# Unit 0 among the own tiles, and the window softmax inside the levels, in a hybrid RWKV-7 and attention layer on eight cores

## Chip, cores and metric
One Trainium2 chip, one program on all 8 of its cores, which share no data. The metric is the device time in microseconds of the slowest core.

## What is computed
One layer for 1024 frames of width 1024, all in float32. Every sub-layer is RMS-normed and modulated by a conditioning vector. The first has two head groups over one projection, the second is a gated convolution FFN.

```
h = modulate(rms_norm(x), sh1, sc1);  proj = h @ w_in
attention: q, k normed per head; per chunk of 64 frames the keys of this chunk and the last
  s = q k^T / 8;  m = max(s, sink);  pe = exp(s - m);  probs = pe / (sum pe + exp(sink - m));  o = probs v
RWKV-7: state = state * w + (state a) b + v k^T;  y = state r     (8 heads of 64, one state each)
x += g1 * concat(rwkv, attention) @ w_out
x += g2 * conv_ffn(modulate(rms_norm(x), sh2, sc2))
```

## The kernel before
Each core makes 128 output frames. The recurrence needs all earlier frames, so each core runs it over a frame of 1024 that ends with its own 128; attention, gates and FFN it does for its own frames alone (plus a halo of 2, and the 256 keys of the window).

The program is written by engine, in order, by hand; engines meet on counting semaphores. `wait_ge` waits, `need` waits unless the count is 0. The order of each engine's queue is fixed, so a wait holds all that stands behind it.

Stages: (1) modulation and nine tiles of the projection for the whole frame (`pre_block`). (2) The eleven **own tiles** (`own_tile`, NOWN): 0 is k, 1 is v (256 columns), 2 to 5 are q (130 columns), 6 (G_TILE) the gate's low rank, 7 to 10 (R_TILE on) r of the four head pairs (132 columns). ScalarE and VectorE take them out of PSUM (`own_copy`, `own_mix`). SyncE loads the weights into `wring`, two tiles a load, and each later load waits until `own_mm` has counted the tiles whose place it takes. (3) The attention: squares and per-head norms of q and k (`asq`, `asd`), GpSimd's rearranged q (`stg`), three chunks of scores (`s_qk`), their maximum, exponentials, division (`normed`), transposes (`p_turn`), product with v (`o_mm`), and the copy into `mix` (`attended`). (4) The recurrence in chunks, in eight **units** (head pair j, half of the frame): unit `it` is j = it // 2, par = it % 2. For a unit VectorE, ScalarE and GpSimd make decays (`cs`, `pb`, `pinv`), `km`, `kk`, `t2` and the products `kb`, `ar`, `khb` (`scaled`); TensorE makes `am_mm` (four banks), VectorE `within` cuts from them Lm, Km and Tr; `turn` transposes v, ar and khb through bank 7 and ScalarE's `turned` copies them to `nat`; `lt_mm` turns Lm. Then the inverse of I + L is built: `first_blocks` and five **levels** (NLEV), each `double(lev, 0)` and `double(lev, 1)`, between which VectorE's `joint` makes Pm and ScalarE's `rt_evac` copies. In the next unit `miss` and `fix` polish it, and `w_mm` makes wd. In the levels of unit it the chain of the states of unit it-1 runs (`u_mm`, `s_mm`, `state`), and in between stand the preparations of unit it+1 (`kk_sum`, `kk_norm`, `decays`, `k_scaled`, `kk_unit`) and `lora_split`. (5) Output projection, FFN of 22 tiles with weights streamed by SyncE through ten slots.

The order around the change, before. TensorE: own tiles 0 to 5, four `lora`, tile 6, the q and k square sums, v turned, `kk_sum(0)`, tiles 7, 8, scores 0, 1, tile 9, scores 2, tile 10 (lines 1216 to 1253), then in unit 0 `am_mm`, behind a wait for all three score copies, the three `p_turn`, `lt_mm(0)`, the three `o_mm`, four turns with `lt_mm(1)`, and `first_blocks`, which waits for `o_ev`. ScalarE: all six `own_copy`, the square, the sigmoids, `squares(0)`, log and exp of q and k, `kk_norm(0)`, `decays(0)`, the exponentials of three chunks. VectorE: the score loop of lines 797 to 816 with `kk_unit(0)` in it, then `within` with `normed` between (lines 911 to 935), `attended`, `squares_low(1)`, the clearing of `sh`, then the preparations of unit 1 and the levels. GpSimd: `stg`, `scaled(0)` (lines 1083 to 1087), then for each unit the identity added to Tr, in unit 0 the clearing of Pm behind `o_ev`, the identity taken from Lm (line 1102), `scaled(it + 1)`, and the even half of vu.

## Time and profile before
| | us |
|---|---|
| median of 3 runs (range) | 626.84 (626.48 to 628.09) |
| profiled execution, its time | 626.78 |
| its span, slowest core (6) | 625.0 |
| cores 0 to 3, spans; mean granted clock | 605.1 to 610.0; 0.99 |
| cores 4 to 7, spans; mean granted clock | 621.3 to 625.0; 0.95 to 0.96 |
| TensorE, VectorE, ScalarE, GpSimd busy, core 6 | 577.3, 422.9, 299.1, 179.3 |

The profile is of one execution. Times are microseconds from the first instruction of core 6. Between the dies the spans differ because of the granted clock in the last 140 us (0.99 on core 0, 0.83 on core 4 in 485 to 625 us), which is the FFN and lies behind all that is changed. PE is TensorE's matmul row, PEld its weight loads, DVE VectorE, ACT ScalarE, POOL GpSimd, SPq SyncE's DMA queue. Line 1117 is the matmul helper, so its rows are told apart by their tiles.

### The profile page before, as it was taken

How to read it: one execution, taken by the hardware profiler on the slowest of the kernel's cores; microseconds unless marked ns; L12 is line 12 of the kernel's file. 1: busy time of each engine (PE TensorE's matmuls, PEld its weight loads, DVE VectorE, ACT ScalarE, POOL GpSimd, SP SyncE). 2: the span in 40 equal slices, each digit the busy share in tenths (PEclk: the TensorE clock that was granted, in tenths of full speed). 3: DMA queues.
4: the chain of work that ended last, by engine and by line, in shares of the span. 5: the costliest groups of instructions: out<-in, count | busy, mean ns of one | idle time of the engine just before them, and what ended most of it. 6: DMA issues, size and time to landing. Idle time of an engine off the chain costs nothing.

```text
span 625.0 us, 10891 instructions; the slowest of 8 cores (605.1 to 625.0 us)
## 1 busy us (share of the span) xinstructions
PE 577.3 (92%) x4183; PEld 500.5 (80%) x4183; DVE 422.9 (68%) x842; ACT 299.1 (48%) x539; POOL 179.3 (29%) x140
## 2 busy tenths in 40 slices
PE   0799999999858999999999999999998899999996
PEld 0588888889746788878887888888877899999995
DVE  1899878764597666956695857873531557777775
ACT  4566212123745765767467665734421633333332
POOL 0301213110146443423434151612000163443441
PEclk9999999999968999999999999999999988888887
DMA  8996789754200010000100010002041799999100
GB/s 237 346 341 208 201 276 323 253 192 173 98 1 0 10 69 2 0 11 9 60 2 2 1 68 3 1 2 102 2 148 55 245 335 341 344 347 353 55 2 34
DMA packets 16546, 82.03 MB, mean 131 GB/s; under 512 B 1648, under 2 KB 2416, under 8 KB 13680
## 3 DMA queue, kind: packets, MB, share of 16 engines
q1 hardware_dynamic: 16496, 81.34, 38.7%
q8 instruction: 34, 0.56, 0.4%
q14 instruction: 16, 0.13, 0.1%
HBM read 80.81 MB, written 0.52 MB: 130 GB/s over the span
## 4 chain that ended last, share of the span: by engine, by line
PE 78%; DVE 9%; ACT 4%; DMA 3%; SPq 2%; issue 2%; DVEq 0%; ACTq 0%
PE ps L1117 75%; DMA adas<-adaw 3%; PE ps L1199 2%; DVE sh L844 1%; PE ps L1390 1%; DVE Lm L896 1%; DVE Tr L899 1%; SPq L264 1%; DVE km L736 1%; DVE Km L897 1%; SPq L276 1%; ACT L563 1%; DVE XR L851 1%; ACT XR L470 1%; SPq L258 0%
## 5 line engine op out<-in xcount | busy, mean ns | idle before, releaser
L1117 PEld LDWEIGHTS ps<-h,slot 128*128 128x128 f32 x704 | 96.0, 217 | 3.5 <-issue 1.7
L1117 PE MATMUL ps<-h,slot 128*128 128x130 f32 x704 | 96.4, 304 | 1.5 <-DVE h L1002 1.5
L1111 POOL TENSOR_TENSOR dlo<-slot,dhi 128x1024 fp32r<-128x1024 f32 x22 | 52.0, 2366 | 133.5 <-ACT dhi L603 133.5
L650 DVE SCALAR_TENSOR_TENSOR junk<-adat,cond 128x1024 f32<-128x1024 f32 x40 | 65.0, 1624 | 13.8 <-DMA adat<-adaw 11.6
L844 DVE SCALAR_TENSOR_TENSOR sh<-sh,pend,ps 64x64 f32<-64x64 f32 x128 | 35.7, 279 | 41.4 <-PE ps L1117 39.3
L470 ACT ACTIVATE XR<-ps 128x512 fp32r<-128x512 f32 x80 | 47.6, 597 | 33.1 <-PE ps L1117 32.6
L882 DVE TENSOR_TENSOR Pm<-ps,con 128x256 fp32r<-128x256 f32 x80 | 33.3, 422 | 37.7 <-PE ps L1117 36.7
L1117 PE MATMUL ps<-XR,Pm 128*128 128x256 f32 x320 | 55.2, 295 | 0.0
L1093 POOL TENSOR_TENSOR Tr<-Tr,con 128x256 fp32r<-128x256 f32 x32 | 23.4, 731 | 106.5 <-DVE Tr L899 106.5
L1046 POOL TENSOR_TENSOR wlo<-wraw,whi 128x1024 fp32r<-128x1024 f32 x9 | 22.8, 2539 | 97.5 <-ACT whi L348 97.5
L1030 DVE TENSOR_TENSOR alo<-gu,ahi 128x128 fp32r<-128x128 f32 x22 | 45.4, 2063 | 0.8
L608 ACT ACTIVATE gu<-ps,vec 128x128 f32<-128x128 f32 x44 | 17.8, 454 | 57.6 <-PE ps L1117 57.6
L1117 PE MATMUL ps<-HI,whi 128*128 128x512 f32 x144 | 44.9, 392 | 0.0
L1117 PE MATMUL ps<-LO,whi 128*128 128x512 f32 x144 | 44.4, 390 | 0.0
L1117 PE MATMUL ps<-HI,wlo 128*128 128x512 f32 x144 | 44.4, 389 | 0.0
L1117 PEld LDWEIGHTS ps<-XR,Pm 128*128 128x128 f32 x320 | 43.0, 190 | 1.6 <-issue 1.6
L1117 PE MATMUL ps<-Pm,XR 128*128 128x128 f32 x256 | 41.1, 283 | 2.3 <-ACT XR L470 1.5
L1117 PEld LDWEIGHTS ps<-Pm,XR 128*128 128x128 f32 x256 | 33.6, 191 | 8.0 <-issue 5.4
L1018 DVE SCALAR_TENSOR_TENSOR gu<-ps,vec,gu 128x128 f32<-128x128 f32 x44 | 15.3, 347 | 32.3 <-ACT gu L608 32.3
L461 ACT ACTIVATE vu<-ps 64x128 f32<-64x128 f32 x64 | 17.5, 273 | 40.4 <-PE ps L1117 38.9
L348 ACT ACTIVATE whi<-wraw 128x1024 fp32r<-128x1024 f32 x9 | 9.4, 1057 | 50.1 <-DMA wraw<-wpre 50.1
L1117 PEld LDWEIGHTS ps<-HI,wlo 128*128 128x128 f32 x144 | 27.0, 188 | 5.7
(237 smaller groups left out, 1298.5 us busy)
## 6 DMA issues: line engine op xcount, KB each, us to landing
slot<-wffn SPq DMA_DIRECT2D x22, 1536.0 KB, 20.4
adat<-adaw SPq DMA_DIRECT2D x40, 512.0 KB, 7.2
wring<-wown SPq DMA_DIRECT2D x5, 1024.0 KB, 6.9
wraw<-wpre SPq DMA_DIRECT2D x9, 512.0 KB, 6.2
X<-xF SPq DMA_DIRECT2D x4, 1024.0 KB, 12.5
adas<-adaw SPq DMA_DIRECT2D x8, 512.0 KB, 14.8
wo<-wout SPq DMA_DIRECT2D x4, 1024.0 KB, 4.9
con<-consts SPq DMA_DIRECT2D x1, 736.0 KB, 13.0
```

Source lines behind the costliest of these rows:

```text
L461: act.activation(vu[ip % 2][HALVES[1], c, :], ps[HALVES[1], 6, 0:P], ACT.Copy).then_inc(sem("u"), 1)
L470: act.activation(Rt[:, G4[g], :], pairs(g)[:, :, 1, :], ACT.Copy).then_inc(sem("rt"), 1)
L608: act.activation(gu[:, 2 * (f % 2) + p, :], ps[:, f % 4, p * TOK + HALO:(p + 1) * TOK], ACT.Identity, bias=vec[:, c + 3:c + 4], scale=vec[ ...
L650: dve.scalar_tensor_tensor(out=junk[:, :], in0=adat[:, n % 4, :], scalar=1.0, in1=cond[:, :], op0=ALU.mult, op1=ALU.mult, accum_out=mod[:, ...
L844: dve.scalar_tensor_tensor(out=sh[d, c + 1, d], in0=sh[d, c, d], scalar=pend[ip % 3][d, c:c + 1], in1=ps[d, 6, 2 * P + d.start:2 * P + d.s ...
L882: dve.tensor_tensor(firsts(Pm[lev][:, G4[g], :], lev), firsts(quad(4 + g), lev), firsts(bc(cm(C_LEV + lev), 4), lev), ALU.mult).then_inc(s ...
L1018: step(dve.scalar_tensor_tensor(out=g, in0=u[:, 1:OWN + 1], scalar=vec[:, c + 1:c + 2], in1=g, op0=ALU.mult, op1=ALU.add))
L1030: dve.tensor_tensor(alo[:, f % 3, :], gu[:, 2 * (f % 2), :], ahi[:, f % 3, :].bitcast(F32), ALU.subtract).then_inc(sem("act_made"), 1)
L1046: pool.tensor_tensor(wlo[n % 3][:, :], wraw[n % 3][:, :], whi[n % 3][:, :].bitcast(F32), ALU.subtract).then_inc(sem("wlo_made"), 1)
L1093: pool.tensor_tensor(Tr[par][:, qs, :], Tr[par][:, qs, :].bitcast(F32), bc(ident, 2), ALU.add).then_inc(sem("t0"), 1)
L1111: pool.tensor_tensor(dlo[:, f % 4, :], slots[f % RING][:, 2 * D:], dhi[:, f % 4, :].bitcast(F32), ALU.subtract).then_inc(sem("dlo"), 1)
L1117: return pe.matmul(dst, lhsT, rhs, start=start, stop=stop, skip_group_check=True)
```

## The change
Own tiles are made in the order 0, 1, 2, 3, 6, 4, 5, 7, 8, 9, 10 (`OWN_ORDER`, `own_made`), with the loras behind tile 3. `squares`, `decays`, `kk_norm`, `kk_unit` and `scaled` of unit 0 come ahead of the norms of q and k, and `am_mm` and `within` of unit 0 ahead of tiles 9 and 10 and of the scores. The scores stand behind them in other banks (`S_PLACE`). Maximum, exponentials, division, `p_turn`, `o_mm` and `attended` are dealt out over the levels of units 0 and 1, chunk 2's last steps over the start of unit 2. The exponentials are written over the scores (`pe_` is gone), `pt` has one buffer, and `sb_s`, `pt`, `vna`, `sm` get other places. In unit 0 the turns alternate with `lt_mm(1)` and `first_blocks`. `k_scaled(1)`, `lora_split(1)`, `kk_unit(1)` and the clearing of `sh` move into unit 0's levels. On GpSimd the identity is taken from Lm behind `scaled(it + 1)` in every unit.

```diff
@@ banks, places @@
-        S_BANK = (4, 0, 2)
-        P_BANK = (6, 4, 5)
+        OWN_ORDER = (0, 1, 2, 3, 6, 4, 5, 7, 8, 9, 10)
+        S_PLACE = ((4, 0), (6, 0), (4, 2 * P))
+        P_BANK = (6, 7, 7)
@@ scalar @@
-            for m in range(G_TILE):
+            squares(0)
+            for m in range(4):
                 own_copy(m)
...
             for n in range(4):
                 lora_out(n // 2, n % 2, bank=n)
-            squares(0)
             own_mix(G_TILE)
...
             act.preload_act_table_set(LOGS)
+            decays(0)
+            own_copy(4)
+            kk_norm(0, bank=2)
+            own_copy(5)
+            act.wait_ge(sem("pads"), 3)
+            act.wait_ge(sem("own_copied"), G_TILE)
+            act.activation(asq[:, :], aqk[:, :], ACT.Square).then_inc(sem("qsq"), 1)
+            own_mix(R_TILE)
             act.wait_ge(sem("qn_mm"), 1)
...
+                if it == 1:
+                    exps(1, 0)
                 if begin:
                     l_turned(0)
                     turned(it, 0)
+                if it == 0:
+                    l_turned(1)
...
                 rt_evac(it, 0, 0)
-                turned(it, 3)
+                if it == 0:
+                    turned(0, 2)
+                if it:
+                    turned(it, 3)
                 rt_evac(it, 0, 1)
+                if it == 0:
+                    turned(0, 3)
...
                 for lev in range(NLEV):
+                    if it == 0 and lev == 1:
+                        exps(0, 1)
                     for g in range(2 if lev < NLEV - 1 else 0):
                         rt_evac(it, lev + 1, g)
+                    if (it, lev) in ((0, 3), (1, 2), (1, 4)):
+                        probs_turned(it + (lev == 4))
...
+                    if it == 0 and lev == 0:
+                        exps(0, 0)
+                    if it == 1 and lev < 3:
+                        exps(1 + (lev > 0), (1, 0, 1)[lev])
@@ vector @@
             lora_split(0)
+            squares_low(0)
             decay_sum(0)
             k_scaled(0)
             own_mix(G_TILE)
-            squares_low(0)
+            kk_unit(0)
+            own_mix(R_TILE)
...
+                if it == 2:
+                    attended(2)
...
                 if it == 0:
+                    own_mix(R_TILE + 3)
                     for e in range(QCH):
-                        attended(e)
+                        scores(e)
                     squares_low(1)
-                    dve.wait_ge(sem("ada_used"), NADA - KT)
-                    step(dve.memset(sh[:, :, :], 0.0))
-                    done()
+                    maxima(0)
...
                     chain_s(pi, lev)
+                    if (it, lev) == (1, 3):
+                        normed(2)
                     if lev < NLEV - 1:
                         joint(lev + 1, 1)
                     else:
                         inverse(it, 0)
                         inverse(it, 1)
-                    if nxt and lev == 0:
+                    if it == 0 and lev == 0:
+                        k_scaled(1)
+                    if it == 0 and lev == 1:
+                        lora_split(1)
+                    if it == 0 and lev in (3, 4):
+                        maxima(lev - 2)
+                    if (it, lev) in ((0, 2), (1, 1)):
+                        normed(it)
+                    if (it, lev) in ((0, 4), (1, 3)):
+                        attended(it)
+                    if nxt and lev == (0 if it else 1):
                         kk_unit(it + 1)
+                    if it == 0 and lev == 4:
+                        dve.wait_ge(sem("ada_used"), NADA - KT)
+                        step(dve.memset(sh[:, :, :], 0.0))
+                        done()
@@ gpsimd @@
+            scaled(0)
             pool.wait_ge(sem("qn"), 2)
             for e in range(QCH):
                 pool.tensor_copy(stg[:, e, :].rearrange("p (t s) -> p t s", s=CH), qs[:, :, e * CH:(e + 1) * CH]).then_inc(sem("staged"), 1)
-            scaled(0)
...
-                    pool.wait_ge(sem("o_ev"), QCH)
+                    pool.wait_ge(sem("s_qk"), QCH)
...
-                pool.wait_ge(sem("lt_mm"), it * 2 + 2)
-                pool.tensor_tensor(Lm[:, :, :], Lm[:, :, :], bc(ident, NQ), ALU.subtract).then_inc(sem("xs"), 1)
                 pool.wait_ge(sem("nat"), (it + 1) * NCP)
                 if it + 1 < NU:
                     scaled(it + 1)
+                pool.wait_ge(sem("lt_mm"), it * 2 + 2)
+                pool.tensor_tensor(Lm[:, :, :], Lm[:, :, :], bc(ident, NQ), ALU.subtract).then_inc(sem("xs"), 1)
@@ tensor @@
-            for m in range(G_TILE):
+            for m in range(4):
                 own_tile(m)
...
             own_tile(G_TILE)
+            own_tile(4)
+            pe.wait_ge(sem("lora_ev"), 4)
+            kk_sum(0, bank=2)
+            own_tile(5)
+            own_tile(R_TILE)
             pe.wait_ge(sem("qsq"), 1)
...
+                if e == 1:
+                    pe.wait_ge(sem("own_mixed"), NOWN - G_TILE)
+                if e == 2:
+                    pe.wait_ge(sem("s_ev"), 1)
...
+                if e == 1:
+                    pe.wait_ge(sem("aro"), 2)
+                need(pe, "o_ev", e)
...
+                    pe.wait_ge(sem("o_ev"), 1)
...
-                        pe.wait_ge(sem("s_ev"), QCH)
+                        pe.wait_ge(sem("nrm"), 1)
+                        pe.wait_ge(sem("vn"), 1)
...
+                if it == 2:
+                    o_mm(2)
...
                 if it == 0:
-                    pe.wait_ge(sem("own_mixed"), NOWN - G_TILE)
-                    for e in range(QCH):
-                        p_turn(e)
-                if it == 0:
+                    own_tile(R_TILE + 2)
+                    own_tile(R_TILE + 3)
+                    s_qk(0)
+                    s_qk(1)
                     lt_mm(0)
-                    for e in range(QCH):
-                        o_mm(e)
+                    s_qk(2)
+                    pe.wait_ge(sem("s_ev"), QCH)
                 if begin:
                     need(pe, "nrm", it + 2 if it and nxt else 0)
                     turn(it, 0)
...
+                if it == 0:
+                    lt_mm(1)
                 if begin:
                     turn(it, 1)
...
                 first_blocks(0)
-                turn(it, 3)
+                turn(it, 3 if it else 2)
                 first_blocks(1)
+                if it == 0:
+                    turn(0, 3)
...
                 for lev in range(NLEV):
                     double(lev, 0)
                     chain_s(pi, lev)
+                    if (it, lev) == (1, 3):
+                        o_mm(1)
+                    if (it, lev) == (1, 4):
+                        p_turn(2)
                     double(lev, 1)
                     rows_of_pair(lev)
+                    if (it, lev) in ((0, 3), (1, 2)):
+                        p_turn(it)
+                    if (it, lev) == (0, 4):
+                        o_mm(0)
                     chain_u(pi, 1 + lev)
```

## Rows read from the trace of the kernel before
**Rows 1.** The page, part 4: the chain that ended last, shares of the span.
```profile
PE 78%; DVE 9%; ACT 4%; DMA 3%; SPq 2%; issue 2%; DVEq 0%; ACTq 0%
```

**Rows 2.** Windows of core 6: window, its us, then busy us (instructions), PEclk, DMA.
```profile
142.00:174.00 32.00, 30.13 (x221) 26.62 (x219) 17.20 (x32) 18.50 (x37) 4.41 (x8) 1.00 0.34 117
174.00:198.00 24.00, 14.87 (x96) 11.16 (x96) 20.97 (x44) 10.85 (x31) 13.88 (x14) 0.64 0.00 1
198.00:212.00 14.00, 12.53 (x89) 10.64 (x89) 9.51 (x20) 11.06 (x20) 7.46 (x8) 1.00 0.03 11
226.00:243.00 17.00, 16.73 (x142) 14.78 (x141) 8.76 (x24) 9.71 (x19) 7.29 (x7) 1.00 0.18 63
```

**Rows 3.** TensorE's timeline: start, us, engine, line, out<-in, count, [idle before <-releaser].
```profile
142.67 14.21 PE L1117 MATMUL ps<-X,wring 128*128 128x256 f32 x96
...
159.85 1.88 PE L1117 MATMUL ps<-asq,blk_r 128*128 128x512 f32 x4
...
177.92 1.99 PE L1117 MATMUL ps<-kb,ar 64*64 64x128 f32 x32 [3.86 <-DVE sb_s L799]
...
182.27 1.08 PE L1260 MATMUL ps<-con,pe__109 128*128 128x128 f32 x4 [2.36 <-DVE pe__109 L823]
...
187.43 3.00 PE L1117 MATMUL ps<-pt,vna 128*64 128x256 f32 x12
...
198.21 0.50 PE L1117 MATMUL ps<-khi,blk_r 128*128 128x512 f32 x1
...
216.21 0.67 PE L1117 MATMUL ps<-kb,ar 64*64 64x128 f32 x16 [0.18 <-ACT Tr L493]
...
260.64 0.66 PE L1117 MATMUL ps<-Pm,XR 128*128 128x128 f32 x4 [0.43 <-DVE Pm L882]
```

**Rows 4.** DMA issues from 149 to 151 us: size and us to landing.
```profile
wring<-wown SPq DMA_DIRECT2D x1, 1024.0 KB, 5.6
```

**Rows 5.** ScalarE's timeline, 158 to 192 us.
```profile
158.25 0.67 ACT L379 ACTIVATE sg<-ps,vec 128x512 f32<-128x512 f32 x1
...
158.82 0.68 ACT L379 ACTIVATE aa<-ps,vec 128x512 f32<-128x512 f32 x1
...
162.71 1.28 ACT L434 ACT_TABLE_LOAD   x1
...
165.15 1.06 ACT L437 ACTIVATE asd<-asd 128x1024 f32<-128x1024 f32 x1
...
171.21 0.40 ACT L448 ACTIVATE pe__109<-sb_s,sm 128x128 f32<-128x128 f32 x1 [2.21 <-DVE sm L812]
...
191.06 0.69 ACT L407 ACTIVATE nat<-ps,vec 128x512 f32<-128x512 f32 x1 [1.31 <-PE ps L1199]
```

**Rows 6.** VectorE's timeline, 169 to 291 us.
```profile
169.30 0.68 DVE L799 COPY sb_s<-ps 128x512 f32<-128x512 f32 x1
...
173.82 0.69 DVE L806 TENSOR_REDUCE sm<-sb_s 128x4 f32<-128x512 f32 x1
...
179.28 0.42 DVE L896 TENSOR_TENSOR Lm<-ps,con 128x256 f32<-128x256 f32 x1
...
191.70 1.02 DVE L943 MEMSET sh<- 128x1152 f32 x1 [0.19 <-issue]
...
256.39 2.67 DVE L736 TENSOR_SCALAR km<-aa,vec,omka 128x512 f32<-128x512 f32 x1
...
290.95 0.55 DVE L736 TENSOR_SCALAR km<-aa,vec,omka 128x512 f32<-128x512 f32 x1
```

**Rows 7.** GpSimd's timeline, first product of scaled(0) and Lm minus identity.
```profile
168.76 1.27 POOL L1067 TENSOR_TENSOR kb<-km,pinv 128x512 f32<-128x512 f32 x1
...
256.40 2.38 POOL L1102 TENSOR_TENSOR Lm<-Lm,con 128x1024 f32<-128x1024 f32 x1 [1.18 <-PE ps L1390]
```

**Rows 8.** The chain in order of time: start, us, what.
```profile
190.44 0.60 PE ps L1199 x4
...
202.00 2.09 PE ps L1117 x16
```

More of the change, by code:

```diff
@@ L920, in _ @@
                     within(0)
-                if it == 0:
-                    own_mix(R_TILE + 3)
-                    normed(0)
                 chain_s(it - 2, 6)
@@ L927, in _ @@
                 if it == 0:
-                    normed(1)
+                    own_mix(R_TILE + 2)
                 if end:
@@ L1478, in _ @@
                     need(pe, "aro", 2 * (it // 2))
+                    need(pe, "o_ev", QCH if it > 1 else 0)
                     kk_sum(it + 1)
@@ L1518, in _ @@
                     w_mm(2)
-                if begin:
+                if begin and it:
                     lt_mm(1)
```

95 lines of the change are left out of this document (36 added, 59 removed).

## The prediction
> **What bounds the kernel now.** I read the chain of waits first: 78% of it is TensorE [rows 1], so elsewhere the time is TensorE's. Then the stages of core 6 [rows 2]. In its ring of own tiles (142 to 174 us) TensorE is busy 30.13 of 32 us; in the levels of unit 1 (226 to 243) 16.73 of 17. Between them, 174 to 198, it is busy 14.87 of 24 us at a mean granted clock of 0.64, while VectorE is busy 20.97. That is the softmax of the sliding window and the first part of unit 0, standing one after the other. The change is aimed there. The levels of unit 0 (198 to 212) leave TensorE 1.5 us idle and VectorE 4.5. Last I read the engines' timelines for the two landmarks that I use: the norm sum of unit 1 (kk_sum(1)) starts at 198.21, the second half of am_mm of unit 1 at 216.21 [rows 3]. Everything from there on follows TensorE's program, so what is gained at the second landmark, less what is added later, is the result. The sum is made against the profiled execution of 626.78 us (span 625.0), which stands at the median of the runs shown, 626.84.
>
> **Part 1, up to unit 0's products.** Six tiles take 14.2 us [rows 3]: two of 256 columns at 3.5, four of 130 at 1.8. In the new order tile 3 ends at about 153.3, the four lora products take 1.1 (to 154.4), then tile 6. Its load is issued when the second tile is done (149.8) and lands after 5.6 us [rows 4], at 155.4. So TensorE waits 1.0 us; before, that load was ready. Tile 6 then ends at 157.3, tile 4 at 159.1, the norm sum 159.6, tile 5 161.4, tile 7 163.2. ScalarE in its new order: four sigmoids of 0.58 from 153.9, mix of tile 6 at 157.4, VectorE's half of it, sigmoid 158.4, table load 1.28 (159.7), decays two passes of about 0.6 (160.9), copy of tile 4, kk_norm 1.2 (162.3), copy of tile 5, square 1.06 (163.7) [rows 5]. TensorE's sums of squares, 1.88 at [rows 3], run 163.7 to 165.5, ScalarE's log and exp of 1.06 to 1.1 each end at 167.7, VectorE's q and k scaling (1.4 us for both, from 512-column passes of 0.69 at [rows 6]) at 169.1. VectorE meanwhile has made kk and t2 of unit 0 by 163.6, GpSimd's three passes of 1.2 to 1.3 [rows 7] give kb at 166.1. So am_mm(0) and (1), waiting now for nrm and vn instead of three score copies, start behind tile 8 at 167.7, not at 177.92 [rows 3], and take 1.1 at full clock. GpSimd's staging copies, three of 0.37, moved behind scaled(0), come at 169.2 and are not late for the first scores at 172.3.
>
> **Part 2, scores.** VectorE makes four groups of Lm, Km, Tr, three instructions of 0.42 that overlap by 0.1, so about 1.0 a group [rows 6]: 169.9 to 174.2 with one own_mix between, and tile 10's own_mix to 174.5. TensorE runs tiles 9 and 10 to 172.3, the first scores to 172.9, and then waits 1.6 us, because the second scores need bank 6 and so that last own_mix. Scores 1, lt_mm(0), scores 2: 176.4. Three score copies of 0.68 [rows 6] end at 177.2, and the turns start there. GpSimd's clearing of Pm now waits for the third scores (176.5); its first part is done a microsecond later, before joint(0,0) needs it.
>
> **Part 3, turns.** A turn takes TensorE 0.6 [rows 8] and ScalarE 0.7 [rows 5] and has one bank, so before they alternated. Now lt_mm(1) and the first blocks (1.0 each half) fill the gaps (both halves of a doubling took 2.09 [rows 8]). Working through: turn 0 177.2, lt_mm(1) 177.8, turn 1 178.6 (waits for nat), blocks 179.2, turn 2 180.2, blocks 180.8, turn 3 181.8, its copy 182.5 to 183.2 behind two rt_evacs, kk_sum(1) 183.25. Against 198.21: **15.0 us gained** at the first landmark.
>
> **Part 4, levels of unit 0.** Here it is given back. VectorE, with 9.51 of 14 us busy before [rows 2], takes on the scaled k of unit 1 (about 1.4, estimate from three such passes), lora_split 0.5, maxima(1) and (2) (a reduction of 0.69 and small ones [rows 6]: 2.0 and 1.2), normed(0) 1.1, attended(0) 0.2, the clearing of sh 1.02: 7.4 us. 9.5 + 7.4 is over 14, so VectorE becomes the bound of this stage. ScalarE gets eight passes and reads of exps(0) (0.39 each head, 1.7 with the sink) and probs_turned 0.6; TensorE one p_turn and one o_mm, 0.6 and 0.5 at full clock (before, one p_turn took 1.08 and three o_mm 3.00 [rows 3], at the lower level, so half of each). Followed instruction by instruction without collisions: doubling 1 starts 186.8, 2 189.8, 3 192.2 to 192.8, 4 195.3, maxima(2), attended(0) and the memset end at 200.2, kk_raw(2), squares, the inverse's copies, and am_mm(1) of unit 1 at 203.6. That is 12.6 us before 216.21. Against it: collisions. km of a unit, SBUF to SBUF, takes 0.55 us alone and 2.67 when GpSimd subtracts the identity from Lm (2.38) at the same time; it ends when that ends [rows 6, 7]. In the new levels four such pairs overlap: G1 with ar (1.1), the normed product with khb (1.5), maxima(1) with khb or the subtraction (1.7). They would add up to 4.3 us, 8.3 gained. I take half, as which of two starts first is chance: **10.3 at the second landmark.** The subtraction itself, now behind scaled(1), ends at 197.6 to 198.8, just as miss(0) wants it.
>
> The Trainium skill, "SBUF — State Buffer", section "Who interferes with whom", says that a VectorE instruction in a two-port mode or with two SBUF inputs and a GpSimd one block each other for the whole instruction. By that rule each overlap is paid in full, the second rival below; the two km rows agree with it.
>
> **Part 5, unit 1 and after.** TensorE is full there (16.73 of 17 [rows 2]), so all it gets counts: p_turn(1), p_turn(2), o_mm(1), o_mm(2), 2 x 0.6 + 2 x 0.5 = 2.2 us. exps(1) of 0.8 ahead of l_turned delays the turns by 0.5. normed(1) stands between joint(2,1) and joint(3,0) with 1.1 us where VectorE idles about 1.1; if GpSimd's kb and khb are met, 2.5. normed(2) stands ahead of joint(4,1). Stalls of 1.0 to 2.4, I take 1.5. Sum 4.2. The move of "Lm minus identity" frees km in even units: TensorE lost 0.43 there behind joint(0) [rows 3], found twice: 0.9 back; lowest end nothing. kk_sum(3)'s wait for o_ev and u_mm's for the first o_ev are met long before: cost nothing, since attended(0) is done four microseconds ahead; without that cover u_mm would hold TensorE for its remainder.
> Net 10.3 - 4.2 + 0.9 = 7.0: **619.8 us**. The FFN's loads hang on wd_mm and down_mm, which move with it.
>
> **The rivals.**
> A. No collision costs anything: 12.6 - 0.5 - 2.2 - 1.0 + 0.9 = 9.8 gained, 617.0. For it: a score copy out of PSUM took 0.68 while GpSimd was in its first kb product [rows 6, 7], so not every pair collides. Against: km's 2.67.
> B. Every collision is paid: 8.3 - 0.5 - 2.2 - 2.4 = 3.2 gained, 623.6. For it: VectorE is the bound of the new levels, so it has no slack to hide them in.
> C. Slower: TensorE's clock. Before, it went to the lower level after 3.86 us without a matmul ahead of am_mm [rows 3] and the stretch came out at 0.64 [rows 2]. If the stops at 172.9 to 174.6 and 176.4 to 177.2 and the sparse levels leave it there, each microsecond of matmul costs one more. The levels of unit 0 hold 12.53 us of it [rows 2]: 619.8 + 9 to 12 = 629 to 632. It decides from 7 us of matmuls at the lower level. Against: no stop is over 1.7 us, and the levels ran at 1.00 with 1.5 idle.
> D. The chain does not get shorter: the softmax leaves its place but the levels' VectorE work takes all of it, 626.8. For it only the 9.5 + 7.4; against, the 9 us of idle TensorE in 174 to 198, which work in the levels cannot all refill.
>
> **Numbers.** Forecast 0.60, A 0.15, B 0.13, C 0.07, D 0.05. The range takes in A and B with 1 us on either side for the bounds of parts 1 to 3 (a clock dip of 1 to 2 us of matmuls among the turns; a load later than 5.6): 616.0 to 624.6. A measurement of this kernel tells about 0.3% (1.9 us) from no change: faster 0.87, same 0.06, slower 0.07.
>
> **What would show it.** In the profile after: a gap of about 1 us ahead of tile 6; am_mm near 168; one gap of 1.6 us in front of the second scores; kk_sum(1) at 183.3; am_mm(1) of unit 1 between 203.6 and 207.9; the levels of unit 0 with VectorE over 90% busy and some of its passes ending with a GpSimd one; km at 0.55 in even units; granted clock 1.0 from 177 on. A clock of 0.5 over the levels would make it wrong, or kk_sum(1) after 188.

## The result, and the profile after

The kernel before took 628.21 us (median of 22 runs beside these), the changed one 626.12 (22 runs): ratio 0.996, 95% interval 0.9947 to 0.9972. So it is faster, by 2.5 us by the ratio (2.1 by the medians) and not by the 7.0 forecast. The profiled execution took 624.58 us, its span is 622.8. In the FFN at the end the cores of one die or of both run at a lower clock in many executions of either kernel, which is why one chip gave 613 and another 628 us for the same kernel, and why the ratio, which leaves out executions with one die behind the other, differs from that of the medians; the landmarks below all lie ahead of the FFN.

The page of the slowest core, core 5: busy time, the clock granted in 40 slices, and the chain.

```profile
PE 575.3 (92%) x4183; PEld 498.8 (80%) x4183; DVE 418.4 (67%) x842; ACT 298.9 (48%) x539; POOL 179.5 (29%) x140
...
PEclk9999999999979899999999999999999988888888
...
PE 65%; DVE 15%; DMA 10%; ACT 5%; issue 3%; SPq 1%; POOL 0%; DVEq 0%; ACTq 0%
```

TensorE has 65% of the chain instead of 78% [rows 1]. That is not the change: 12 of these points are the modulation at the start of the program (its weights' DMA 8%, VectorE's product of them 5%), ahead of all that is changed. The clock is not whole in the slices 12 and 14 (a slice is 15.6 us: 171 to 187 and 202 to 218 us). Two stages of the change lie there.

A core starts its own tiles between 141 and 147 us, so positions are compared **relative to the start of the first own tile of the same core**. TensorE's timeline of core 5, first tile 145.10 (before, core 6: 142.67 [rows 3]):

```profile
145.10 10.64 PE L1148 MATMUL ps<-X,wring 128*128 128x256 f32 x64
...
157.57 3.85 PE L1148 MATMUL ps<-X,wring 128*128 128x132 f32 x32 [0.70 <-DMA wring<-wown]
...
166.02 1.98 PE L1148 MATMUL ps<-asq,blk_r 128*128 128x512 f32 x4 [0.54 <-ACT asq L441]
...
170.06 1.10 PE L1148 MATMUL ps<-kb,ar 64*64 64x128 f32 x32
...
177.27 0.71 PE L1148 MATMUL ps<-aqk,stg 64*128 64x128 f32 x8 [1.66 <-DVE rfr L786]
...
180.04 0.48 PE L1230 MATMUL ps<-con,pkv 128*128 128x128 f32 x1 [0.79 <-DVE sb_s L820]
...
188.02 0.50 PE L1148 MATMUL ps<-khi,blk_r 128*128 128x512 f32 x1 [0.83 <-ACT nat L411]
...
211.87 0.67 PE L1148 MATMUL ps<-kb,ar 64*64 64x128 f32 x16 [0.40 <-ACT Tr L498]
```

The stops are the forecast ones: ahead of tile 6 (0.70 here, 0.25 to 1.5 over the cores), ahead of the second scores (1.66), ahead of the turns (0.79). But the turn at 180.04 already runs slowly: its single products take 0.48 against 0.33 on core 1 of the same execution. Two cores side by side, windows from the first own tile: window, its us, busy us of PE, PEld, DVE, ACT, POOL, PEclk, DMA. Core 1:

```profile
145.78:177.00 31.22, 29.27 (x234) 25.90 (x232) 18.64 (x38) 18.34 (x31) 10.35 (x13) 1.00 0.29 100
177.00:186.20 9.20, 6.66 (x56) 5.51 (x56) 6.12 (x13) 4.77 (x8) 6.38 (x8) 1.00 0.01 2
186.20:210.50 24.30, 20.69 (x134) 17.03 (x135) 20.27 (x40) 15.74 (x35) 9.80 (x8) 0.86 0.02 6
```

Core 5, the slowest:

```profile
177.00:188.00 11.00, 9.11 (x56) 8.03 (x56) 5.68 (x12) 5.04 (x8) 6.19 (x7) 0.69 0.01 1
188.00:211.80 23.80, 20.67 (x134) 16.76 (x134) 20.18 (x40) 15.48 (x34) 9.77 (x8) 0.86 0.02 7
```

The same 56 matmuls of the turns take 6.66 us of TensorE on core 1 and 9.11 on core 5, which loses 2 us of time there. In the levels both fall to 0.86. All eight cores, in us from the first own tile (each from TensorE's timeline of its core, the start of the operation less the start of the tile); "clean" are the cores 0 and 1 of after, whose clock fell in the levels of unit 0 alone, and the six of before that kept theirs once it had come back at 190:

| landmark | before, clean | before, core 6 | after, clean | after, others |
|---|---|---|---|---|
| kk_sum(1) | 53.3 to 53.6 | 55.5 | 40.4, 40.7 | 41.2 to 42.9 |
| am_mm(1) of unit 1 | 71.6 to 71.9 | 73.5 | 64.7, 64.7 | 65.3 to 67.0 |
| am_mm of unit 2 | 102.5 to 102.8 | 104.4 | 99.2 | 99.8 to 103.1 |
| FFN begins | 347.4 to 347.8 | 349.4 | 343.2 | 343.8 to 347.1 |

So core 0 is 12.9 us ahead at the first landmark, 6.9 at the second, 3.3 at the third and 4.3 at the FFN. "Clean" is not quite whole: of the eight cores of after only 2 and 6 had a granted clock of 1.00 through the levels of unit 0, and they took 23.7 us for them, against 24.0 and 24.3 on the clean two. Cores 2 and 6 fell in the turns and in unit 1 instead. The slowest of eight cores sets the time, and it is seldom clean.

Where the levels of unit 0 lose it, VectorE and GpSimd of core 1. VectorE:

```profile
194.07 1.23 DVE L778 TENSOR_SCALAR G<-gg,vec 128x130 f32<-128x130 f32 x1
195.23 1.37 DVE L780 SCALAR_TENSOR_TENSOR G<-bon,vec,gg 128x130 f32<-128x130 f32 x1
196.52 0.74 DVE L900 TENSOR_TENSOR Pm<-ps,con 128x256 fp32r<-128x256 f32 x2
197.18 1.27 DVE L837 TENSOR_TENSOR sm<-sm 128x4 f32<-128x4 f32 x1
...
200.10 1.94 DVE L826 TENSOR_SCALAR sb_s<-sb_s,vec 128x256 f32<-128x256 f32 x1
```

GpSimd:

```profile
194.03 1.19 POOL L1100 TENSOR_TENSOR ar<-kk,pb 128x512 f32<-128x512 f32 x1 [2.13 <-DVE t L763]
195.18 1.27 POOL L1101 TENSOR_TENSOR kb<-kk,t 128x512 f32<-128x512 f32 x1
196.52 1.91 POOL L1103 TENSOR_TENSOR khb<-kb,pb 128x1024 f32<-128x1024 f32 x1
...
199.53 2.36 POOL L1136 TENSOR_TENSOR Lm<-Lm,con 128x1024 f32<-128x1024 f32 x1
```

Read the ends: G at 195.30 (ar 195.22), the second G at 196.60 (kb 196.45), sm at 198.45 (khb 198.43), sb_s at 202.04 (Lm 201.89). Four of VectorE's passes end just behind a GpSimd pass. The sm product has four columns and takes 0.15 where nothing runs beside it; the second G took 0.34 in the kernel before, and the sb_s pass 0.34 in a run below in which nothing ran beside it. Beyond those times the four lose 4.6 us (G 0.9, by the second G's time alone; 1.0; 1.1; 1.6).

km of unit 2, on core 5 after the change, where 2.67 was before [rows 6]:

```profile
255.67 0.55 DVE L755 TENSOR_SCALAR km<-aa,vec,omka 128x512 f32<-128x512 f32 x1
```

### The profile page after: what moved, and what is told of

Read it like the earlier page. It is cut to its first block, busy times and chain, and to the rows that moved or that the text cites. A ratio compares the mean times of both kernels' runs of the same rounds, so it can differ in the third digit from the quotient of the medians.

```text
span 622.8 us, 10906 instructions; the slowest of 8 cores (602.6 to 622.8 us)
## 1 busy us (share of the span) xinstructions
PE 575.3 (92%) x4183; PEld 498.8 (80%) x4183; DVE 418.4 (67%) x842; ACT 298.9 (48%) x539; POOL 179.5 (29%) x140
## 4 chain that ended last, share of the span: by engine, by line
PE 65%; DVE 15%; DMA 10%; ACT 5%; issue 3%; SPq 1%; POOL 0%; DVEq 0%; ACTq 0%
PE ps L1148 61%; DMA adat<-adaw 8%; DVE junk L669 5%; PE ps L1230 2%; DVE sh L862 1%; PE ps L1421 1%; DVE X L676 1%; DMA wraw<-wpre 1%; DVE Lm L914 1%; DVE Km L915 1%; DMA wring<-wown 1%; DVE Tr L917 1%; DVE XR L869 1%; SPq L262 1%; ACT L578 0%
## 5 line engine op out<-in xcount | busy, mean ns | idle before, releaser
L900 DVE TENSOR_TENSOR Pm<-ps,con 128x256 fp32r<-128x256 f32 x80 | 33.7, 423 | 45.7 <-PE ps L1148 44.6
L475 ACT ACTIVATE XR<-ps 128x512 fp32r<-128x512 f32 x80 | 47.3, 597 | 31.1 <-PE ps L1148 30.9
L1148 PE MATMUL ps<-XR,Pm 128*128 128x256 f32 x320 | 56.6, 301 | 0.0
L1148 PEld LDWEIGHTS ps<-XR,Pm 128*128 128x128 f32 x320 | 44.3, 195 | 1.2 <-issue 1.0
L1098 POOL TENSOR_TENSOR kb<-km,pinv 128x512 f32<-128x512 f32 x8 | 10.3, 1290 | 77.6 <-PE ps L1148 31.8
## 6 DMA issues: line engine op xcount, KB each, us to landing
X<-xF SPq DMA_DIRECT2D x4, 1024.0 KB, 12.9
```

Source lines behind the costliest of these rows:

```text
L475: act.activation(Rt[:, G4[g], :], pairs(g)[:, :, 1, :], ACT.Copy).then_inc(sem("rt"), 1)
L900: dve.tensor_tensor(firsts(Pm[lev][:, G4[g], :], lev), firsts(quad(4 + g), lev), firsts(bc(cm(C_LEV + lev), 4), lev), ALU.mult).then_inc(s ...
L1148: return pe.matmul(dst, lhsT, rhs, start=start, stop=stop, skip_group_check=True)
```

## The experiments

The theories at this point: **V**, the levels of unit 0 are bound by VectorE, and what was put there is paid in full; **K**, TensorE's clock falls in stretches with gaps between the matmuls, and the slowest core pays. Times are medians; a kernel is compared with the one before on the same chip (613.24, 628.82, 613.33 and 628.11 us on chips A, B, C, D), and by the landmarks. The changed kernel was run on the first chip, on B and on D, not on A and C, so there it is compared by the landmarks only. For B and D, and for the kernels run once, there is no interval, and their medians are rough; the landmarks carry the argument.

### On chip A

**The subtraction alone.** The kernel before, with GpSimd's Lm minus identity behind scaled(it + 1):

```diff
-                pool.wait_ge(sem("lt_mm"), it * 2 + 2)
-                pool.tensor_tensor(Lm[:, :, :], Lm[:, :, :], bc(ident, NQ), ALU.subtract).then_inc(sem("xs"), 1)
                 pool.wait_ge(sem("nat"), (it + 1) * NCP)
                 if it + 1 < NU:
                     scaled(it + 1)
+                pool.wait_ge(sem("lt_mm"), it * 2 + 2)
+                pool.tensor_tensor(Lm[:, :, :], Lm[:, :, :], bc(ident, NQ), ALU.subtract).then_inc(sem("xs"), 1)
```

> The kernel before with one edit: GpSimd takes the identity from Lm behind scaled(it + 1) in every unit. If freeing km in the even units is worth what the prediction gave it, two stalls of 0.43 us of TensorE go and the run is 0.9 us shorter (0.1%, ratio 0.9986). If the stall was hidden by ScalarE's copies behind it, nothing changes; in either case km is 0.55 us in every even unit. From unit 2's am_mm to the FFN the changed kernel was 1.2 us shorter on undisturbed cores; this run should show the same 1.2 there if this edit is its cause.

Measured: 612.21 us, ratio 0.9973 (0.9953 to 0.9992). The FFN begins at 345.9 to 346.4 on the six clean cores instead of 347.4 to 347.8: 1.5 us, of which 1.0 lies between unit 2 and the FFN (244.0 us instead of 245.0, as in the changed kernel) and 0.3 between the first two landmarks. km of unit 2 takes 0.55 here too. The term of 0.9 was right; the 1.2 of the expectation is 1.0 by the rows.

**The subtraction of unit 0 early**, in the changed kernel:

```diff
+                if it == 0:
+                    pool.wait_ge(sem("lt_mm"), it * 2 + 2)
+                    pool.tensor_tensor(Lm[:, :, :], Lm[:, :, :], bc(ident, NQ), ALU.subtract).then_inc(sem("xs"), 1)
                 pool.wait_ge(sem("nat"), (it + 1) * NCP)
...
-                pool.wait_ge(sem("lt_mm"), it * 2 + 2)
...
+                if it:
+                    pool.wait_ge(sem("lt_mm"), it * 2 + 2)
...
```

> The changed kernel, with the subtraction of unit 0 alone put back ahead of scaled(1), where GpSimd is idle for 8.2 us. Theory V (VectorE's collisions with GpSimd in unit 0's levels are paid in full): maxima(1), 1.93 us for its first pass beside the subtraction, falls to 0.8 and am_mm(1) of unit 1 comes 1.1 to 1.9 us earlier. Theory K (TensorE's granted clock gives the gain back): no more than 0.3 us earlier, since TensorE's work is unchanged.

Measured: 608.73, ratio 0.9923 (0.9896 to 0.9949). The core that fell in the levels alone has am_mm(1) at 64.4 instead of 64.7 and the FFN at 342.8 instead of 343.2. That 0.4 us is not what the place is worth. Cores 4, 6 and 7 kept their clock through the levels (they had fallen in the turns), and took 22.1 us from landmark to landmark, where the changed kernel's cores with a whole clock there took 23.7. Core 2 of the changed kernel, then core 4 of this one:

```profile
183.92:207.63 23.71, 17.83 (x135) 14.55 (x135) 20.13 (x41) 15.53 (x34) 9.83 (x8) 1.00 0.02 7
```

```profile
188.77:210.87 22.10, 17.75 (x135) 14.54 (x135) 18.51 (x41) 15.53 (x34) 7.41 (x7) 1.00 0.02 7
```

VectorE's sb_s pass, on core 4, with the subtraction gone from beside it:

```profile
202.40 0.34 DVE L826 TENSOR_SCALAR sb_s<-sb_s,vec 128x256 f32<-128x256 f32 x1
```

It had taken 1.96 on core 2. So 1.6 us of VectorE's time are gone, and the stage is shorter by the same 1.6, within V's 1.1 to 1.9. On the cores whose clock fell in the levels for 7 or 8 us (0, 1, 5) the pass takes 0.34 too, but the stage 24.0 to 24.3, as in the changed kernel with such a drop: VectorE is busy 1.6 us less and waits for the slower matmuls instead. **This collision is paid in full where the clock is whole, and hidden behind the slow matmuls where it is not.**

**The turns in the old order**, all else of the change kept:

```diff
-                if it == 0:
-                    lt_mm(1)
                 if begin:
                     turn(it, 1)
...
-                turn(it, 3 if it else 2)
+                turn(it, 3)
                 first_blocks(1)
-                if it == 0:
-                    turn(0, 3)
...
```

> The changed kernel, with the turns, lt_mm(1) and first blocks of unit 0 in the order of before. The prediction's part 3 makes this worth about 1.4 us at the first landmark (two turns that wait 0.9 each for the copy, less the 0.8 that the new order itself waits ahead of kk_sum(1)). Theory K: TensorE is sparser here, so more cores drop to the lower clock and those lose 2 us more. If VectorE bounds the levels alone, the second landmark comes only 0 to 0.7 us later.

Measured: 613.02, ratio 0.9976 (0.9957 to 0.9994). One core kept its clock up to the levels: kk_sum(1) at 40.9, only 0.5 later than with the new order, and am_mm(1) at 64.8 as before. The other seven fell in the scores and turns, with kk_sum(1) at 42.4 to 45.7. A window of one of them, core 4, over scores and turns:

```profile
174.00:192.00 18.00, 13.80 (x79) 11.90 (x78) 8.28 (x19) 7.47 (x13) 7.46 (x9) 0.62 0.00 1
```

By latency alone the new order of the turns is worth half a microsecond; what it does besides is to leave fewer gaps, and the falls are shorter: six of the seven stood at the lower clock for 11 us or more, and kk_sum(1) was at 44.1 to 45.7, where cores of the changed kernel that fell in the turns came back after 7 or 8 us and had it at 42.5 to 43.7 on all chips. Whether fewer cores fall is not shown, as with the new order 4, 3 and 7 of eight did in three profiles. This spoke for K.

**Unread matmuls in two gaps.** Six products of 256 columns whose output nobody reads: four in the 1.66 us ahead of the second scores, two behind the third:

```diff
+            def fill(n, bank):
+                for _ in range(n):
+                    mm(ps[:, bank, HALF // 2:], ident, cm(C_LEV, 2))
...
+                    pe.wait_ge(sem("own_mixed"), NOWN - G_TILE - 1)
+                    fill(4, 7)
                     pe.wait_ge(sem("own_mixed"), NOWN - G_TILE)
...
                     s_qk(2)
+                    fill(2, 3)
```

> The changed kernel, with six matmuls more that nothing reads: four of 256 columns in TensorE's stop of 1.66 us ahead of the second scores, two in the stop behind the third. They add matmul work and no result. Theory K: cores that stood at the lower clock between 180 and 187 us no longer do, the first landmark is 40.4 us behind the first own tile on all cores (40.4 to 42.9 over the cores now), and the slowest core gains 2 us. Theory V: the first landmark moves on some cores, but the second not, as VectorE holds the levels; then under 0.5 us.

Measured: 608.89, ratio 0.9916 (0.9889 to 0.9944). kk_sum(1) at 40.7 to 41.2 on seven cores, 41.9 on one, where the changed kernel had 42.6 to 42.9 on four. More work on TensorE makes the stage shorter, by about 2 us on a core that fell. But the clock falls in the levels on six of the cores, on some of them for twice as long, so am_mm(1) is at 64.4 to about 67.5: a drop was moved as much as removed. The cores that kept their clock through the levels took 23.7 us for them, those with a short drop 23.9 to 24.3, those with one twice as long about 26: **in the levels of this kernel a short drop costs only 0.2 to 0.6**, since VectorE is the bound there. It is paid in the turns and in unit 1, and also in the levels once a collision is gone (22.1 against 24.0 to 24.3, above).

### On chip B

**The changed kernel again.**

> The changed kernel as it is, once more, beside the kernel before on one chip. From its first profile: every core stands at the lower granted clock for some 7 us at some point between the turns of unit 0 and the levels of unit 1, so the distance from first own tile to the second am_mm of unit 1 spreads over 64.7 to 67.6 us. Theory K expects the spread again and a ratio near 0.996; theory V alone would have all cores within 0.5 us.

Measured: 623.83, 5.0 below the kernel before. kk_sum(1) 40.4 to 43.7, am_mm(1) of unit 1 64.3 on the best core.

**VectorE's work earlier.** The clearing of sh between the two halves of unit 0's first joint, k_scaled(1) and lora_split(1) behind the second half, kk_unit(1) at level 0 instead of 1:

```diff
-                for g in range(2):
-                    joint(0, g)
+                joint(0, 0)
+                if it == 0:
+                    dve.wait_ge(sem("ada_used"), NADA - KT)
+                    dve.wait_ge(sem("own_mm"), NOWN)
+                    step(dve.memset(sh[:, :, :], 0.0))
+                    done()
+                joint(0, 1)
+                if it == 0:
+                    k_scaled(1)
+                    lora_split(1)
...
-                    if nxt and lev == (0 if it else 1):
+                    if nxt and lev == 0:
                         kk_unit(it + 1)
```

> The changed kernel, with VectorE's clearing of sh between joint(0,0) and joint(0,1) of unit 0, where it idles 1.95 us, k_scaled(1) and lora_split(1) behind joint(0,1), where it idles 2.5 us, and kk_unit(1) in level 0. No instruction is added or taken away; 2.9 us leave the levels. Theory V (VectorE bounds unit 0's levels): the second landmark comes 1.5 to 3 us earlier on every core. Theory K: below 0.5 us on the average of the cores, with the spread unchanged. A third way: GpSimd's products start earlier and meet other passes, so only 0.5 to 1 us comes.

Measured: 619.78, 9.0 below the kernel before and 4.0 below the changed one. am_mm(1) at 60.5 to 61.3 on the four cores that kept their clock, 62.6 to 63.4 on the four that fell in the turns; none fell in the levels. That is 4.1 us at the second landmark where V had 1.5 to 3. From landmark to landmark all eight cores take 20.0, against 23.7 with a whole clock in the changed kernel: 3.7 us are VectorE's order, and the rest is the drop in the levels that no core has any more. V holds, and was priced too low.

**Chunks 1 and 2 of the softmax left out** (their exps to attended; their attention output is cleared):

```diff
-                if it == 1:
-                    exps(1, 0)
...
-                    if (it, lev) == (1, 3):
-                        o_mm(1)
-                    if (it, lev) == (1, 4):
-                        p_turn(2)
...
+                    dve.memset(mix[:, 0:4, 2:TOK], 0.0)
```

> The changed kernel without the exponentials, division, transposes, product with v and copy of chunks 1 and 2 (their part of the attention's output is cleared instead), that is without all that the change adds to units 1 and 2. The prediction's part 5 has these cost 4.2 us: the distance from the second am_mm of unit 1 to the first of unit 2, 34.5 us on undisturbed cores now against 30.8 before, should come back to 30.8 to 31.0. If what is lost there is the lower clock, cores that drop in unit 1 stay at 34 or more.

Measured: 621.51. From am_mm(1) of unit 1 to am_mm of unit 2 it takes 30.9 us on the cores that kept their clock there, against 34.5 in the changed kernel and 30.9 before. So the additions to unit 1 cost 3.6 us. The core that fell in unit 1 takes 33.6, where such cores of the changed kernel took 36.8.

**Unread matmuls in the levels too**, two, one and two in the levels 0 to 2 on top of the six:

```diff
+                    if it == 0 and lev < 3:
+                        fill((2, 1, 2)[lev], 6)
```

> The changed kernel with the six unread matmuls of the fillers run and five more in unit 0's levels 0 to 2 (two, one, two, of 256 columns), where TensorE stops for 0.5 to 1.2 us. Theory K: the drop of the clock inside unit 0's levels goes as the one in the turns did; the second landmark is 64.4 to 65 us behind the first own tile on at least seven of the eight cores and the slowest core gains 2 to 3 us over the changed kernel. If VectorE's waits still leave TensorE idle at the end of the levels, the drop comes later instead and nothing is gained over the fillers run.

Measured: 622.85. Four cores kept their clock all the way (am_mm(1) 64.4 to 64.8, FFN at 342.8 to 343.2); the other four fell later, at the end of the levels or in unit 1. Only 1.0 us below the changed kernel. Filling TensorE doesn't shorten what VectorE bounds: the levels take 23.7 on these four, as on the changed kernel's cores with a whole clock there. The four also show what the change alone is worth without any fall behind the first own tile: the FFN at 342.8 to 343.2.

### On chip C

**Only the clearing earlier**:

```diff
-                for g in range(2):
-                    joint(0, g)
+                joint(0, 0)
+                if it == 0:
+                    dve.wait_ge(sem("ada_used"), NADA - KT)
+                    dve.wait_ge(sem("own_mm"), NOWN)
+                    step(dve.memset(sh[:, :, :], 0.0))
+                    done()
+                joint(0, 1)
...
```

> The changed kernel with only the clearing of sh moved out of unit 0's level 4, to between joint(0,0) and joint(0,1). The vector_early run brought the second landmark from 64.7 to 60.6 us behind the first own tile on its undisturbed cores. If VectorE's time in the levels counts microsecond for microsecond, this part alone gives 1.0 to 1.1: 63.6. If it is the scaled k, the split and kk_unit ahead of the waits of levels 1 to 3 that matter (they stood ahead of joint and of GpSimd's products), this gives 1.0 and they the other 3.

Measured: 607.83 in one run. Best am_mm(1) at 64.0 and 64.2, on two cores that fell in the levels: 0.6 to 0.7 earlier for an instruction of 1.02. The one core with a whole clock in the levels (6) took 22.4 us for them instead of 23.7: there it gives 1.3, its whole length and a little more, and where TensorE is slowed, part of it is hidden.

**Tile 4 ahead of tile 6**, to hide the 0.7 us wait for the load:

```diff
-        OWN_ORDER = (0, 1, 2, 3, 6, 4, 5, 7, 8, 9, 10)
+        OWN_ORDER = (0, 1, 2, 3, 4, 6, 5, 7, 8, 9, 10)
```

> The changed kernel with own tile 4 ahead of tile 6, so that the wait for the load of tiles 6 and 7 (0.7 us on the slowest core) has work under it. The load is no longer waited for; but ScalarE's table load and all behind it come 1.8 us later on that chain. If the chain through ScalarE (mix, sigmoid, table, decays, norm, square) bounds this stage, as the prediction's part 1 worked it out, the first landmark comes 0.5 to 1 us later; if TensorE does, 0.7 us earlier.

Measured: 611.78 in one run. Worse: am_mm of unit 0 at 26.0 to 27.7 instead of 24.5, kk_sum(1) at 41.9 at best. The load's wait is gone, but tile 6 feeds ScalarE's chain of sigmoid, table load and decays, and that is what unit 0's products wait for. On five cores the clock also fell among the own tiles, 22 us from the first, where it was whole on every core of the changed kernel; they are those with am_mm at 27.7.

**VectorE's work earlier, and the six unread matmuls.**

```diff
+                    fill(4, 7)
...
+                    fill(2, 3)
...
+                if it == 0:
+                    k_scaled(1)
+                    lora_split(1)
...
```

> vector_early with the six unread matmuls of the fillers run ahead of the turns. Four of vector_early's eight cores dropped to the lower clock in the turns and lost 2.1 to 2.5 us. Theory K: none does now, all cores have the second landmark at 60.5 to 61.5 and the FFN's start at 339.0 to 340; against the kernel before the ratio of times is 0.985 to 0.988 (8 us less).

Measured: 603.51, ratio 0.985 (0.9821 to 0.988). The windows of core 0, own tiles, turns, levels:

```profile
143.00:174.20 31.20, 30.25 (x239) 26.85 (x238) 18.79 (x38) 18.33 (x31) 10.48 (x13) 1.00 0.27 87
174.20:183.80 9.60, 8.39 (x66) 6.70 (x64) 8.19 (x17) 5.01 (x8) 6.25 (x7) 1.00 0.01 2
183.80:203.80 20.00, 17.66 (x135) 14.53 (x135) 17.59 (x38) 15.53 (x34) 10.20 (x8) 1.00 0.03 8
```

The levels take 20.0 us instead of 24.3 (core 1, clock 0.86) or 23.7 (core 2, whole clock); VectorE is busy 17.59 of them instead of 20.27 or 20.13. The clock is whole, and so it is on all eight cores, with am_mm(1) at 60.7 to 62.0 (kk_sum(1) 40.7 to 41.1, one 42.0; FFN at 339.1 to 339.5, one 340.4). VectorE's timeline of the same core shows the slots that took the work, and the collisions still there:

```profile
181.06 1.02 DVE L975 MEMSET sh<- 128x1152 f32 x1 [0.19 <-issue]
...
182.64 0.55 DVE L755 TENSOR_SCALAR km<-axx,vec,omka 128x512 f32<-128x512 f32 x1
183.22 0.69 DVE L757 TENSOR_TENSOR km<-pkv,km 128x512 f32<-128x512 f32 x1
...
187.61 1.38 DVE L770 SCALAR_TENSOR_TENSOR bon<-rfr,vec,km 128x130 f32<-128x130 f32 x1
...
190.14 1.21 DVE L778 TENSOR_SCALAR G<-gg,vec 128x130 f32<-128x130 f32 x1
...
192.28 1.13 DVE L837 TENSOR_TENSOR sm<-sm 128x4 f32<-128x4 f32 x1
...
195.19 1.82 DVE L826 TENSOR_SCALAR sb_s<-sb_s,vec 128x256 f32<-128x256 f32 x1
```

Against bon at 0.36 and the times above, these four still lose 4.4 us. So the gain was not won by avoiding collisions. Against core 2 of the changed kernel (23.7 us, whole clock too) 2.5 us are busy time of VectorE that left the stage and 1.2 idle time of VectorE in it (3.6 before, 2.4 now). That the idle time went because kk_unit(1) a level earlier gives GpSimd its input sooner is not shown by a run of its own.

**All of it together**, with unit 0's subtraction early and tile 4 first:

```diff
+        OWN_ORDER = (0, 1, 2, 3, 4, 6, 5, 7, 8, 9, 10)
+                    fill(4, 7)
+                if it == 0:
+                    k_scaled(1)
+                    lora_split(1)
...
```

> The same with unit 0's subtraction of the identity ahead of scaled(1), where GpSimd is idle, and own tile 4 ahead of tile 6. Theory V: maxima(1) loses its 1 us beside the subtraction, so the second landmark is 0.5 to 1 us earlier than in vector_early_fillers; tile 4's place gives or takes as in its own run. Ratio to the kernel before 0.984 to 0.988.

Measured: 605.69, ratio 0.9877 (0.9855 to 0.99): the tile's order spoils it by 2 us. kk_sum(1) is at 42.1 on four cores and at 43.8 on the four whose clock fell among the own tiles; the levels take 19.8, 0.2 less than without the subtraction's move.

### On chip D

What was open was how the 2.5 us of the change, which came out at 5.0 on chip B, split between VectorE and the clock, and whether the subtraction's place counts once VectorE is relieved. Three kernels: the changed one, VectorE's work earlier, and this with the unread matmuls and unit 0's subtraction early (edits as above).

```diff
+                if it == 0:
+                    pool.wait_ge(sem("lt_mm"), it * 2 + 2)
+                    pool.tensor_tensor(Lm[:, :, :], Lm[:, :, :], bc(ident, NQ), ALU.subtract).then_inc(sem("xs"), 1)
...
+                    fill(4, 7)
...
```

> The changed kernel as it is. Ratio 0.992 to 0.997 to the kernel before, with the distance from first own tile to the second am_mm of unit 1 spread over 3 us or more across the cores.

> vector_early on the same chip. If VectorE's order is the larger share, ratio 0.988 to 0.991, some 3 to 4 us below the changed kernel; if the clock is, 0.992 or more. Half of the cores drop to the lower clock in the turns and lose about 2 us; none drops in the levels.

> vector_early with the six unread matmuls and unit 0's subtraction of the identity ahead of scaled(1). Theory: full clock on all cores from the first own tile on, ratio 0.985; the subtraction's new place frees maxima(1) of its wait of 1.0 us, so the second landmark comes at 59.7 to 60.8 us behind the first own tile, 0 to 1 us before that of vector_early_fillers.

Measured, against 628.11: 624.91 (3.2 lower), 619.25 (8.9 lower), 618.12 (10.0 lower). With VectorE's work earlier three cores kept their clock, am_mm(1) at 60.4 to 60.7; five fell in the turns, at 62.6 to 63.3. Core 1, turns and levels:

```profile
176.00:188.00 12.00, 10.42 (x66) 9.12 (x62) 8.13 (x17) 6.05 (x10) 5.36 (x6) 0.72 0.00 1
188.00:208.00 20.00, 17.66 (x147) 14.35 (x147) 18.41 (x39) 16.12 (x34) 10.95 (x9) 1.00 0.03 8
```

With the unread matmuls the clock is whole on all eight cores, am_mm(1) at 60.4 to 61.3. Core 1 of that kernel over the same two stages:

```profile
172.10:182.70 10.60, 9.42 (x70) 7.63 (x68) 9.23 (x19) 5.85 (x10) 9.10 (x9) 1.00 0.01 2
182.70:202.50 19.80, 17.64 (x134) 14.50 (x135) 17.17 (x38) 15.65 (x34) 8.02 (x8) 1.00 0.03 8
```

The subtraction's place gives 0.2 to 0.3 us there (the levels take 19.8 instead of 20.0), not the 1.0 expected: sb_s takes 0.34 instead of 1.82, but behind it VectorE now stops five times, 0.15 to 0.61 us each, four of them for TensorE. The median moved by 1.1 only, though five cores gained 2: on this chip the FFN's lower clock sets which core ends last.

## Why the prediction was right or wrong

**Its sign held, its size did not**: 2.5 us against 7.0, and 626.12 lies outside the range of 616.0 to 624.6.

**The step that failed is the clock, which the sum had at nothing** ("granted clock 1.0 from 177 on"). Its terms in us, once for the cores that came last to the FFN (6 before, 2 after), once for core 0 of both:

| term | forecast | last core | core 0 |
|---|---|---|---|
| parts 1 to 3, at kk_sum(1) | +15.0 | +12.9 | +12.9 |
| part 4, to am_mm(1) of unit 1 | -4.7 | -5.7 | -6.0 |
| part 5, to am_mm of unit 2 | -4.2 | -5.9 | -3.6 |
| km, to the FFN | +0.9 | +1.0 | +1.0 |
| sum | +7.0 | +2.3 | +4.3 |

Core 2's clock fell in the turns, which cost 2.2 us against core 0 (kk_sum(1) at 42.6 instead of 40.4), and in unit 1, which cost 2.3 (36.8 instead of 34.5). Without the two it would have gained 6.8. The four cores that kept a whole clock to the FFN, in the run with unread matmuls in the levels too, reach it 6.2 to 6.6 ahead of core 6 of before. So, counted from core 6, the sum was 0.2 to 0.8 too high by its other terms and 3.9 to 4.5 by the clock.

**Parts 1 to 3, the position held; the credit was counted from a core with a drop of its own.** kk_sum(1) was forecast 40.6 us after the first own tile (183.25 less 142.67); clean cores have 40.4 and 40.7. The waits too: 0.25 to 1.5 ahead of tile 6 (1.0 forecast), 1.66 ahead of the second scores (1.6), am_mm of unit 0 at 24.6 and 24.8 (25.0). But the 15.0 us were counted from core 6 of before, and that core had a second drop that most others lacked:

```profile
193.90:197.10 3.20, 3.20 (x17) 3.20 (x16) 3.10 (x6) 1.63 (x3) 3.20 (x3) 0.50 0.00 0
```

It is most of why core 6 has kk_sum(1) at 55.5 and the others at 53.3 to 53.6 (core 5, which fell later, among them): 1.6 of 2.2 us against core 0. The rest was there before it, as its first drop lasted longer. Counted on core 0 the gain is 12.9. The profile of before had this, and I read one core only.

**Part 4 was mis-sized.** Between the landmarks I gave 20.35 us without collisions and 2.3 for half of them, 22.65 together. With a whole clock the stage takes 23.7, on the clean cores 24.0 and 24.3. Every one of the four collisions took place, 4.6 us as measured above, where the whole had been put at 4.3: rival B's mechanism. The stage is only 3.4 longer than the 20.35, so the rest of the working was about 1.2 too long. Against the 18.3 us of before the stage gives back 6.0 at the second landmark, not 4.7. I had taken half because which of two overlapping passes starts first is chance. In each of the four GpSimd's started first, by 0.04 to 0.66 us, and VectorE's waited.

By the Trainium skill, "SBUF — State Buffer", section "Who interferes with whom", whichever of the two is issued first keeps the shared ports for its whole length. The trace agrees: sb_s ends 0.15 us behind Lm, sm 0.02 behind khb.

Taking a collision away by itself was tried only with unit 0's subtraction: 1.6 us with a whole clock in the levels, 0.2 to 0.3 once VectorE's other work had left them. For the three others the price stays argued from the rows. What V adds is that the collisions need not be avoided: with 2.9 us of VectorE's instructions put where it idled, the same collisions stand in a stage of 20.0 us.

**Part 5 was near.** Unit 1 lost 3.6 us (4.2 forecast), shown by leaving chunks 1 and 2 out. Two windows of TensorE split it, first before on core 0, then after on core 1:

```profile
213.50:244.40 30.90, 30.54 (x263) 26.15 (x263) 21.42 (x51) 19.89 (x36) 12.05 (x11) 1.00 0.11 36
```

```profile
210.52:245.00 34.48, 33.14 (x279) 27.49 (x279) 26.23 (x59) 24.25 (x56) 11.96 (x11) 1.00 0.10 32
```

2.6 us more of matmuls (2.2 forecast) and 1.0 more of idle time (2.0 forecast for stalls and turns). From unit 2 to the FFN 1.0 came back, against 0.9 for km; by itself the move gave 1.5 up to the FFN.

**The sum on core 0**, 4.3, lacks 2.7 to 7.0: 2.1 come from core 6's own drops and 1.3 from part 4, less 0.6 for part 5 and 0.1 for km.

**Rival C's mechanism was there, at a fraction of its price.** In the changed kernel every core falls once or twice between the turns and the levels of unit 1, mostly for about 7 us, though TensorE never stood still over 1.7 us. A fall in the turns costs 2.0 to 2.2 us, one in unit 1 2.3 (cores 2 and 6: 36.8 from am_mm(1) to unit 2 instead of 34.5), a short one in the levels of unit 0 0.2 to 0.6. At the FFN the eight cores are 344.9 on average and 347.1 at worst, against 343.2 clean. Before it was 348.1 on average and 349.4 at worst, 347.6 clean. So the unclean cores take back 1.2 of the 4.4 on average, and 2.1 on the worst core, whose 349.4 less 347.1 leaves 2.3; most of it is the clock. On cores 3 and 7, whose clock fell in the levels alone, it is a later tile 6 (waits of 1.5 and 1.1 us), 0.9 and 0.6 us at the FFN. That is near the measured 2.5. The same kernel gained 5.0 and 3.2 on two other chips: which core falls where, and which of them is also late at its own tiles, differs by chip and run. That part of the spread stays unexplained.

That the clock is the cause in the turns is shown by the unread matmuls: in the five kernels that had them none of 40 cores fell there, while in three profiles of the changed kernel 14 of 24 did. Rival D is excluded by core 0's 4.3; rival A by the levels' 23.7 us against its 20.35.

## What to carry to other kernels

Read a stage's gain from one event to another on each of the cores, and take the undisturbed ones for the mechanism and the worst one for the time. Work moved off the front of a kernel is only hidden where its own engine has idle time: "into the levels" was too coarse, since VectorE was full there and idle ten microseconds earlier, and 3.7 to 4.1 us hung on which of the two it was. Where a change leaves gaps between TensorE's matmuls, count a clock drop on the slowest core, and try a few matmuls that nobody reads: they take the drop away in the stretch in which they stand, though it can come behind them instead. The version with VectorE's work early and six of these took 0.985 (0.9821 to 0.988) of the kernel before, against 0.996 for the change alone. Most of that is VectorE's order: by the medians of chips B and D it alone is at 0.986. The unread matmuls save each core that would have fallen in the turns 2 us, but how much of that reaches the median was not measured apart.

When an edit is judged by a stage, sort the cores by the clock that they had in it. Unit 0's subtraction looked like 0.4 us on a core that had fallen, and was 1.6 on the three that had not.

## What the runs showed of the hardware

The clock fell to its lower level without any long stop. In the changed kernel the longest stop ahead of a drop was 1.67 us. Six unread matmuls kept it at 1.00 through the turns on all 40 cores of the five kernels that had them. With VectorE's work earlier it stayed at 1.00 through the levels on all 40 cores of five profiles, with and without the unread matmuls. It mostly came back after 7 or 8 us, in some cores' levels and turns only after 11 to 18, and eight cores with the same program fell at different places.

A VectorE product of 128 x 4 elements took 1.27 us instead of 0.15 beside a GpSimd product of 128 x 1024, ending 0.02 us behind it: the wait goes by the GpSimd pass, not by the size of the VectorE one. A VectorE pass of 128 x 256 took 1.96 beside GpSimd's subtraction and 0.34 with that moved away. The kernel before held such a row as well: on core 6 a 128 x 4 pass begun at 175.04 took 1.89 us, and ended 0.03 behind khb (174.99, 1.91 us).
